# Value pages in the key tiles: two in a row behind every fourth contraction step, in place of one behind every second

## The chip, the cores and the metric

The kernel runs on 8 cores of one Trainium2 chip. All cores run the same program, each on its own block of prompt rows and its own sample. The metric is the time of the slowest core in microseconds (us), median over several runs.

## The reference, cut to what matters

A two-layer decoder trunk is applied to a prompt of 1024 tokens and to 8 samples of 4 new tokens each. Layer 0 is a pooling mixer. Layer 1 is attention with forget gates:

```
s = q . k / sqrt(64) + c[query] - c[key]      (16 heads of 64)
p = softmax(s);  o = sum over keys of p * v
```

For a sample the keys and values are 4096 past rows, held in 32 pages of 128 rows in a pool in HBM and found by a page table, and 4 new rows. The part of the work that matters here is the last sum of the samples: `o += p[page] @ v[page]` for 32 value pages, all 16 heads.

## The kernel before, in words

Each core computes layer 0 for the whole prompt it needs (1032 columns, in three blocks of 344, 344 and 340), and layer 1 for its own 128 prompt rows and its own sample. Every weight product is done as three products of split operands (high x high, high x low, low x high). The order of the work is written out by hand for each engine, and each engine has one program of its own; semaphores tie them. Five engine programs matter.

TensorE (PE) goes through the list of weight chunks in order. The last ones before the attention heads are the eight key chunks. `key_tile` (line 1016) computes one key tile: 8 contraction steps (`row_step`, whose products are recorded at line 823), 9 products each. From key tile 2 on (`PAGES_FROM`) it puts value pages between the steps: `sample_page(p)` (line 1001) waits until page p is in its buffer and does four products side by side, each on 32 columns of the array (line 1010), into PSUM bank 7; then it counts up `pe_pv`. Key tile f takes pages 4(f-2) to 4(f-2)+3, so tiles 2 to 7 hold pages 0 to 23. Tile 2 also has three turns (transposes) of the samples' probabilities, `sample_turn`, behind steps 1, 3 and 5 (line 998), needed by pages 8 and up. Then come the heads of the prompt (`scores`, `head_scores`, lines 1098 to 1106), two at a time. Pages 24 to 31 are put there, two in a row in each of the first four rounds (line 1207); in round 0 they stand behind the score products of heads 0 and 1.

GpSimd (POOL) gathers the value pages with indirect DMAs (`page_rows`, line 622, recorded at line 635), 512 KB each, in the order of the pages. A buffer is filled again once the page that it held is done (`pe_pv`), so page 5 waits for page 0, and so on. The buffers of the last pages are these (`page_slots`, line 164): pages 15, 20, 23 and 29 share one, 16, 21, 24 and 30 another, 19, 22 and 25 a third. Pages 26, 27 and 28 have buffers of their own, free once the last key tile is done. Between the gathers POOL forms the low parts of the key chunks (line 567), one for each key tile.

SP issues the plain DMAs. When the last key tile is done, it issues a chunk of the output weights, the outputs of the values (lines 545 and 546) and of the keys (line 549) and four further chunks (line 508).

VectorE (DVE) copies each key tile out of PSUM (line 1638). Behind key tile 6 it waits for page 18 and then writes `st_all` (line 1642), which uses buffer space of pages.

ScalarE (ACT) forms the high parts of weights, copies the turned probabilities out (line 747) and does the exponentials.

Of the kernel before, what the change touches and what calls it, by code (L numbers as in the profile page):

```python
# [42 lines left out]
PAGES_FROM, PAGES_A_TILE, PAGES_A_HEAD = 2, 4, 2  # L43
# [182 lines left out]
def build(nc, x_t, state_t, weights, small_w, b_forget, consts, pad, cache_k, cache_v, cache_logf, pages, pages_gu,  # L226
# [3 lines left out]
    with ExitStack() as ctx:  # L230
# [253 lines left out]
        def turned_rows(o):  # L484

            return s_sb[:, 2 * o:2 * o + 2, :, :].rearrange("p u h k -> p (u h k)").rearrange("p (g c q) -> p g c q", g=4, q=NQ)
# [314 lines left out]
        def tensor_program(pe):  # L801
            def tile_start(key):
                half, n = TILE[key]
                if n:

                    pe.wait_ge(tile_free[half], n)
                if key in (("v", 1, "t", 0), ("ft",)):
                    own = [m for c, m in OWN_TILE.items() if c[0] != "w" and own_bank(c) // 3 == half]
                    pe.wait_ge(own_free, max(own) + 1)
                return half  # L810
# [18 lines left out]
            def row_step(half, n, high, low, nk, k, at=0, step=P):  # L829

                c, s = slice(at + step * k, at + step * k + P), SLOT[n]
                return three([half_ps(half)[:, b, 0:width] for b, (_, width) in enumerate(BLOCKS)], w_hi[s][:, c], w_lo[s][:, c],
                             rows(high, k), rows(low, k), k == 0, k == nk - 1)
# [157 lines left out]
            def sample_turn(o):  # L991

                if o == 0:
                    pe.wait_ge(act_e, 2)
                else:
                    pe.wait_ge(act_st, o)
                for i in range(4):
                    mm = nc.tensor.transpose(aux[:, P * i:P * i + P], s_sb[:, 2 * o + i // 2, i % 2, :], ident)
                mm.then_inc(pe_st, 1)

            def sample_page(p):
                if p % TURN_PAGES == 0:
                    pe.wait_ge(act_st, p // TURN_PAGES + 1)
                if p == 0:

                    pe.wait_ge(dve_s, QUADS)
                pe.wait_ge(v_full[PAGE_SLOT[p]], 16 * (PAGE_TURN[p] + 1))
                for j in range(4):
                    c = 8 * (2 * (p // 4 % 2) + j // 2) + 4 * (j % 2)
                    mm = nc.tensor.matmul(b7[32 * j:32 * j + 16, 0:256],  # L1010
                                          turned_rows(p // 8)[:, p % 4, c:c + 4, :].rearrange("p c q -> p (c q)"),
                                          v_pg[PAGE_SLOT[p]][:, 256 * j:256 * j + 256], start=p == 0, stop=p == PAGES - 1,
                                          tile_position=(0, 32 * j))
                mm.then_inc(pe_pv, 1)

            def key_tile(key, n, f):

                half = tile_start(key)
                for k in range(KT):
                    mm = row_step(half, n, h_hi, h_lo, KT, k)  # L1020
                    if k == KT - 1:
                        mm.then_inc(tile_done[half], 1)
                    if f == PAGES_FROM and k in (1, 3, 5):
                        sample_turn((k + 1) // 2)
                    if f >= PAGES_FROM and k % 2:
                        sample_page(PAGES_A_TILE * (f - PAGES_FROM) + k // 2)
                if f == PAGES_FROM - 1:
                    sample_turn(0)

# [7 lines left out]
            for n, c in enumerate(CH):  # L1037
# [33 lines left out]
                elif kind == "o":  # L1071
                    for j in range(4):
                        row_tile(c + (j,), n, y_hi, y_lo, 2, lambda k: pe.wait_ge(dve_y, 4 * g + 2 * (i // 2) + k + 1),
                                 P * j, 512)
                elif c == ("v", 0, 0):
                    first_values()
                    norm_spread(1, ("v", 0, "t", 1))
                    value_tile(g, 2)
                elif kind == "v" and g and i == 0:
                    for j in range(3):  # L1080
                        value_tile(g, j)
                        if (g, j) == (1, 0):
                            forget_back()
                        elif (g, j) == (1, 1):
                            sample_decay_rows()
                        elif g:
                            unit_scores(3 * g + j - 5)
                elif kind in "qg":
                    own_tile(c, n, lambda k: own_rows[:, :, T * k + SEQ - P:T * k + SEQ + NQ])
                elif kind == "k":  # L1090
                    key_tile(c, n, i)
                    if i == 0:
                        unit_scores(QUADS - 1)
# [795 lines left out]
```

## Time and profile before

| | |
|---|---|
| median of 3 runs | 1057.24 us (1056.87 to 1059.18) |
| profiled execution | 1056.46 us |
| its span on the slowest core, core 4 | 1054.7 us |
| spans of all cores | 1044.5 to 1054.7 us |
| PE busy | 1008.4 us, 96% of the span |
| DVE, POOL, ACT busy | 54%, 30%, 19% |
| key tiles with pages (line 823 and 1010) | about 865 to 952 us |
| page products, line 1010 | 256 records, 379 ns each, four side by side |
| copy of a key tile out of PSUM, DVE line 1638 | 1.23 us |
| copy of a turn's result, ACT line 747 | 0.59 us |
| idle times of PE in the head stage, 957 to 1030 us | 0.24 to 1.20 us each, at a granted clock of 1.00 |
| gathers of value pages, line 635 | 32, POOL holds each 0.94 us |

The profile is of one execution. The timeline merges instructions of one kind: start in us, length in us, engine, line, what it writes and reads, and how many. The length of a merged row runs to the modelled end of its last product; the difference between the starts of two rows tells how long the engine was held. An "x8" page row is one page (four products of two passes), an "x16" row two pages.

### The profile page before, as it was taken

The page shows a single profiled execution, that of the slowest core. Times are in us where ns is not written, and L with a number is a line of the kernel's source. Part 1 is how long each engine was busy: PE and PEld are TensorE (multiplying, and loading weights), DVE is VectorE, ACT ScalarE, POOL GpSimd, SP SyncE. Part 2 cuts the span into 40 slices and gives each one's busy share as a digit, 9 for nine tenths or more (in the row PEclk, how much of TensorE's full clock was granted, in tenths as well). Part 3 has the DMA queues.
Part 4 walks back from the last instruction along what each step waited for, and adds up shares of the span by engine and source line. Part 5 has one row for each costly group of instructions (what it writes and reads, how often), then busy time and mean ns, then how long its engine had stood idle before and what let it go on. Part 6 is the DMA issues. An engine that isn't in the chain of part 4 may idle for free.

```text
span 1054.7 us, 16219 instructions; the slowest of 8 cores (1044.5 to 1054.7 us)
## 1 busy us (share of the span) xinstructions
PE 1008.4 (96%) x7258; PEld 954.4 (90%) x7258; DVE 572.3 (54%) x801; ACT 204.2 (19%) x259; POOL 313.9 (30%) x178
## 2 busy tenths in 40 slices
PE   6999999999999999999999999986999999999987
PEld 6999999999999999999999998976999898884556
DVE  6798335473336583336694338679466520015675
ACT  7211111011111001111002115243000020003542
POOL 1312122112122113122213125464444514423211
PEclk9999999999999999999999999998999999999999
DMA  8112021011121111021012022084277714548010
GB/s 255 43 46 61 31 80 41 30 50 51 30 80 41 31 50 51 30 79 42 30 37 64 31 58 67 19 259 141 81 238 242 240 62 157 184 159 249 32 41 21
DMA packets 29023, 93.29 MB, mean 88 GB/s; under 512 B 3413, under 2 KB 5749, under 8 KB 28794
## 3 DMA queue, kind: packets, MB, share of 16 engines
q1 hardware_dynamic: 19482, 58.40, 17.7%
q0 software_dynamic: 9328, 33.84, 10.0%
q8 instruction: 57, 0.93, 0.3%
q14 instruction: 12, 0.10, 0.0%
q10 hardware_dynamic: 144, 0.02, 0.0%
HBM read 90.04 MB, written 2.20 MB: 87 GB/s over the span
## 4 chain that ended last, share of the span: by engine, by line
PE 86%; DVE 10%; DMA 1%; issue 1%; ACT 1%; SPq 0%; DVEq 0%
PE ps L823 64%; PE ps L923 3%; PE ps L924 3%; PE ps L925 3%; PE ps L838 2%; PE ps L878 2%; PE ps L1098 2%; PE ps L1010 2%; PE ps L987 2%; DMA w_raw<-in_weights 1%; DVE pp_nm L1673 1%; PE ps L1141 1%; PE ps L1106 1%; DVE hl L1265 1%; DVE x L1379 1%
## 5 line engine op out<-in xcount | busy, mean ns | idle before, releaser
L567 POOL TENSOR_TENSOR w_lo<-w_raw,w_hi 128x1024 fp32r<-128x1024 f32 (+2 forms) x98 | 225.4, 2309 | 581.7 <-ACT w_hi L655 581.5
L823 PE MATMUL ps<-hl,w_hi 128*128 128x344 f32 (+1 forms) x1824 | 341.0, 322 | 0.8 <-DVE u_sb L1329 0.7
L823 PEld LDWEIGHTS ps<-hl,w_hi 128*128 128x128 f32 x1824 | 296.1, 189 | 12.0 <-issue 12.0
L823 PE MATMUL ps<-hl,w_lo 128*128 128x344 f32 x912 | 193.6, 320 | 0.0
L655 ACT CAST w_hi<-w_raw 128x1024 fp32r<-128x1024 f32 (+2 forms) x105 | 101.5, 973 | 447.3 <-DMA w_raw<-in_weights 446.8
L823 PEld LDWEIGHTS ps<-hl,w_lo 128*128 128x128 f32 x912 | 153.1, 188 | 0.0
L1379 DVE TENSOR_TENSOR x<-x,ps 128x1032 f32<-128x1032 f32 x64 | 78.6, 1228 | 67.2 <-PE ps L823 66.6
L823 PE MATMUL ps<-y_hi,w_hi 128*128 128x344 f32 (+1 forms) x384 | 81.7, 321 | 3.3 <-DVE x L1379 1.8
L823 PE MATMUL ps<-y_lo,w_hi 128*128 128x344 f32 (+1 forms) x384 | 81.1, 320 | 0.0
L823 PE MATMUL ps<-y_hi,w_lo 128*128 128x344 f32 (+1 forms) x384 | 81.0, 319 | 0.0
L923 PE MATMUL ps<-w_hi,hl 128*128 128x256 f32 (+1 forms) x240 | 69.3, 289 | 7.6 <-DVE z_t L1572 7.2
L924 PE MATMUL ps<-w_lo,hl 128*128 128x256 f32 (+1 forms) x240 | 68.4, 285 | 0.0
L823 PEld LDWEIGHTS ps<-y_hi,w_hi 128*128 128x128 f32 x384 | 63.6, 188 | 5.2 <-DVE x L1379 3.4
L925 PE MATMUL ps<-w_hi,hl 128*128 128x256 f32 (+1 forms) x240 | 68.2, 284 | 0.0
L1360 DVE TENSOR_TENSOR t<-ps,r_bc 128x1032 f32<-128x1032 f32 x16 | 19.7, 1232 | 85.4 <-PE ps L823 85.4
L823 PEld LDWEIGHTS ps<-y_hi,w_lo 128*128 128x128 f32 x384 | 64.1, 188 | 0.0
L698 ACT ACTIVATE t<-t 128x1032 f32<-128x1032 f32 x16 | 17.1, 1067 | 242.3 <-DVE t L1360 242.3
L823 PEld LDWEIGHTS ps<-y_lo,w_hi 128*128 128x128 f32 x384 | 63.9, 188 | 0.0
L1638 DVE TENSOR_TENSOR k_all<-ps,r_bc 128x1032 f32<-128x1032 f32 x8 | 9.8, 1228 | 85.4 <-PE ps L823 85.4
L923 PEld LDWEIGHTS ps<-w_hi,hl 128*128 128x128 f32 x240 | 46.1, 192 | 9.1 <-issue 8.6
L1366 DVE SCALAR_TENSOR_TENSOR t<-ps,par,t 128x1032 f32<-128x1032 f32 x16 | 20.7, 1293 | 61.3 <-PE ps L823 60.1
L635 POOL DMA_INDIRECT v_pg<-in_cache_v,v_idx x32 | 30.0, 938 | 59.1 <-PE ps L1010 36.0
(236 smaller groups left out, 1407.4 us busy)
## 6 DMA issues: line engine op xcount, KB each, us to landing
w_raw<-in_weights SPq DMA_DIRECT2D x86, 512.0 KB, 6.8
x<-in_x_t SPq DMA_DIRECT2D x8, 516.0 KB, 12.4
w_raw<-in_weights SPq DMA_DIRECT2D x16, 256.0 KB
s_sb<-decay SPq DMA_DIRECT2D x1, 1024.0 KB, 8.9
w_raw<-in_weights SPq DMA_DIRECT2D x2, 408.0 KB
out_k<-k_all SPq DMA_DIRECT2D x1, 528.0 KB, 19.1
out_y<-out_g SPq DMA_DIRECT2D x2, 264.0 KB, 2.4
k_raw<-in_cache_k,k_idx POOLq DMA_INDIRECT x32
```

The source lines that it names most:

```text
L567: nc.gpsimd.tensor_tensor(w_lo[s][:, 0:width], w_raw[s][:, 0:width], w_hi[s][:, 0:width].bitcast(F32), ALU.subtract).then_inc(pool_wl, 1)
L635: pool.indirect_dma_start(v_pg[at][:, :], None, v_rows, bass.IndirectOffsetOnAxis(ap=v_idx[:, p:p + 1], axis=0)).then_inc(v_full[at], 16)
L655: nc.scalar.copy(w_hi[s][:, 0:width], w_raw[s][:, 0:width]).then_inc(act_wh, 1)
L823: mm = nc.tensor.matmul(out, w, a[b], start=first and i == 0, stop=last and i == 2)
L838: mm = nc.tensor.matmul(half_ps(half)[:, b, 0:width], w, rows[b], start=first, stop=last)
L878: mm = nc.tensor.matmul(ps[:, own_bank(key), 0:2 * OWN].rearrange("p (h t) -> p h t", h=2), w[:, c], both(k), start=k == 0 and w is w_hi[s ...
L923: nc.tensor.matmul(out, high, w_hi[s][:, c], start=k == 0, stop=False)
L924: nc.tensor.matmul(out, high, w_lo[s][:, c], start=False, stop=False)
L925: mm = nc.tensor.matmul(out, low, w_hi[s][:, c], start=False, stop=k == KT - 1)
L987: mm = nc.tensor.matmul(b7[32 * cg:32 * cg + 32, PAGE * hh:PAGE * hh + PAGE], q_bd[:, i, :], kt[:, i, :], start=j == 0, stop=j == 3, tile_ ...
L1010: mm = nc.tensor.matmul(b7[32 * j:32 * j + 16, 0:256], turned_rows(p // 8)[:, p % 4, c:c + 4, :].rearrange("p c q -> p (c q)"), v_pg[PAGE_ ...
L1379: freed(V.tensor_tensor(row, row, half_ps(TILE[key][0]), ALU.add), key)
```

## The change

In `key_tile` the pages are no longer put one behind each odd step (1, 3, 5, 7) but two behind steps 3 and 7. The pages of a tile, their order, their buffers and the turns in tile 2 stay as they are.

```diff
@@ -1022,8 +1022,9 @@
                         mm.then_inc(tile_done[half], 1)
                     if f == PAGES_FROM and k in (1, 3, 5):
                         sample_turn((k + 1) // 2)
-                    if f >= PAGES_FROM and k % 2:
-                        sample_page(PAGES_A_TILE * (f - PAGES_FROM) + k // 2)
+                    if f >= PAGES_FROM and k % 4 == 3:
+                        for p in range(k // 2 - 1, k // 2 + 1):
+                            sample_page(PAGES_A_TILE * (f - PAGES_FROM) + p)
                 if f == PAGES_FROM - 1:
                     sample_turn(0)
```

## Rows read from the trace of the kernel before

**Rows 1.** The page: its first line and the chain that ended last.

```profile
span 1054.7 us, 16219 instructions; the slowest of 8 cores (1044.5 to 1054.7 us)
...
PE 86%; DVE 10%; DMA 1%; issue 1%; ACT 1%; SPq 0%; DVEq 0%
PE ps L823 64%; PE ps L923 3%; PE ps L924 3%; PE ps L925 3%; PE ps L838 2%; PE ps L878 2%; PE ps L1098 2%; PE ps L1010 2%; PE ps L987 2%; DMA w_raw<-in_weights 1%; DVE pp_nm L1673 1%; PE ps L1141 1%; PE ps L1106 1%; DVE hl L1265 1%; DVE x L1379 1%
```

**Rows 2.** Spans and granted clock of all cores: the second slowest.

```profile
core 5: 1051.4 us, clock 0.993
```

**Rows 3.** Timeline of PE (start, length, engine, line): a step without pages, key tile 2.

```profile
866.27 1.11 PE L823 MATMUL ps<-hl,w_hi 128*128 128x344 f32 x6
...
867.70 0.60 PE L998 MATMUL ps<-con,s_sb 128*128 128x128 f32 x4
```

**Rows 4.** Timeline of PE: two steps and one page, key tile 3.

```profile
880.38 1.21 PE L823 MATMUL ps<-hl,w_hi 128*128 128x344 f32 x6
...
881.91 1.11 PE L823 MATMUL ps<-hl,w_hi 128*128 128x344 f32 x6
...
883.42 0.62 PE L1010 MATMUL ps<-v_pg,s_sb 128*16 128x256 f32 x8
883.97 1.21 PE L823 MATMUL ps<-hl,w_hi 128*128 128x344 f32 x6
```

**Rows 5.** Timeline of PE: page 23, then pages 24 to 27 in pairs.

```profile
951.36 0.63 PE L1010 MATMUL ps<-v_pg,s_sb 128*16 128x256 f32 x8
...
958.02 1.04 PE L1010 MATMUL ps<-v_pg,s_sb 128*16 128x256 f32 x16
...
965.82 1.06 PE L1010 MATMUL ps<-v_pg,s_sb 128*16 128x256 f32 x16
966.81 1.09 PE L1141 MATMUL ps<-con,p_p 128*128 128x128 f32 x8
```

**Rows 6.** Timelines of PE and POOL: page 20; gathers of pages 23, 26, 27.

```profile
940.64 0.62 PE L1010 MATMUL ps<-v_pg,s_sb 128*16 128x256 f32 x8
...
941.57 0.94 POOL L635 DMA_INDIRECT v_pg<-in_cache_v,v_idx  x1 [2.65 <-PE ps L1010]
...
951.71 0.93 POOL L635 DMA_INDIRECT v_pg<-in_cache_v,v_idx  x1 [2.05 <-PE ps L823]
952.94 0.94 POOL L635 DMA_INDIRECT v_pg<-in_cache_v,v_idx  x1 [0.30 <-issue]
```

**Rows 7.** Line 635 alone: landing of core 4's gathers issued 889.6 to 948.7 us.

```profile
DMA to landing us min/median/max: 4.4/4.9/5.9
```

**Rows 8.** The same: pages 26 and 27, cores 0 to 3; page 27, core 4.

```profile
DMA to landing us min/median/max: 10.0/10.6/11.2
DMA to landing us min/median/max: 8.2/8.7/9.3
DMA to landing us min/median/max: 9.0/9.3/9.7
DMA to landing us min/median/max: 7.6/8.0/8.3
DMA to landing us min/median/max: 10.1/10.1/10.1
```

**Rows 9.** DMA queues (packets, MB, share of 16 engines): 954 to 957, 957 to 960 us.

```profile
q1 hardware_dynamic: 201, 0.75, 84.1%
q0 software_dynamic: 25, 0.10, 8.8%
...
q0 software_dynamic: 210, 0.79, 77.6%
```

**Rows 10.** Busy times by stretch, core 4: PE, PEld, DVE, ACT, POOL, then PEclk.

```profile
836.00:838.00 2.00, 0.76 (x7) 0.37 (x7) 0.00 (x0) 0.00 (x0) 1.70 (x2) 1.00 0.99 250
838.00:840.00 2.00, 1.91 (x7) 1.75 (x8) 0.62 (x3) 0.00 (x0) 0.06 (x1) 0.51 1.00 285
840.00:842.00 2.00, 2.00 (x10) 2.00 (x9) 2.00 (x3) 0.00 (x0) 0.00 (x0) 0.64 1.01 373
```

## Prediction of the time after

> **What bounds the kernel now.** I read the page first. Its chain of waits lies with TensorE for 86% of the span, and two thirds of it is one line, the contraction step of the row products [rows 1]. So whatever TensorE does in the key stage goes straight into the time, and so does any wait it meets there. The slowest core is core 4; the next one ends 3.3 us earlier (1054.7 against 1051.4) [rows 1, 2], so core 4's path is the one to count. The timeline of TensorE then gives the price of a value page where it stands, and the timeline of POOL with the landing times of its gathers shows how early each page has to be asked for.
>
> Names: T10 and T11 are the moments at which the pairs of pages 20 and 21, and 22 and 23, start in the changed kernel. In the kernel before, pages 20 and 23 start at 940.64 and 951.36 us [rows 5, 6], 10.72 us for three pages, so one page with its two contraction steps takes 3.573 us.
>
> **What the pairing saves.** A contraction step between no pages takes 1.43 us (866.27 to 867.70) [rows 3]; I take 1.42 each for two of them, a hundredth less than this one, as starts are rounded to it. A step just behind a page takes 1.53 us (880.38 to 881.91), the step just ahead of one 1.51 (881.91 to 883.42), and the page holds TensorE 0.55 us (883.42 to 883.97) [rows 4]. So a page costs 0.55 and some 0.10 on either side. Two pages in a row exist in the head stage: from 965.82 to 966.81, 0.99 us for both [rows 5]. The second page of a pair therefore costs 0.44, not 0.55.
>
> Four steps and two pages after the change: 1.53 + 1.42 + 1.42 + 1.51 + 0.99 = 6.87 us. Before: 2 x 3.573 = 7.15. That is 0.28 a pair. Key tiles 2 to 7 hold 24 pages, 12 pairs: 3.3 us. The bounds: at least the 0.11 of the page itself, if the edges of the steps stay as they are (1.3 us in all), at most 0.11 + 0.10 + 0.10 = 0.31 a pair (3.7 us). Nothing covers these steps, so all of it is on the path. I take 3.3, since both kinds of step have rows of their own. In tile 2 the three turns of the probabilities stay behind steps 1, 3 and 5; they lose the page behind them in two places of three, and their own count does not change, so I book the tile like the others. The waits that ride on them keep their cover: the turns now stand 2.8 us apart instead of 4.0, and ScalarE's copy in between takes 0.59.
>
> **What it moves: the release of pages.** The first page of each pair now runs two steps later, right ahead of its partner. POOL's gathers (line 635) wait for the page that held the buffer before. POOL starts one 0.93 us after the page that frees it starts (page 20 at 940.64, gather of page 23 at 941.57) [rows 6]. For nearly all pages the buffer is freed two pairs or more ahead of its use, 13.7 us less at most 1.4 us for the release, and the gathers of this stage land 4.4 to 5.9 us after their issue [rows 7]; those are covered. POOL's own queue is covered too: the residues of the key chunks stand ahead of the gathers as before and wait for ScalarE, not for pages. VectorE's wait for page 18 ahead of st_all falls 0.9 us behind the start of that pair, while VectorE still copies the tile out of PSUM for 1.2 us: no cost. SP waits only for the key tiles and the last page: nothing moves there. Three pages have short leads.
>
> Page 23 takes its buffer from page 20, one pair earlier. Its gather starts at T10 + 0.93, it is wanted at T10 + 6.87 + 0.44 = T10 + 7.31: 6.4 us for a landing of 4.4 to 5.9. Covered, with 0.5 us to spare at the worst row.
>
> Page 24 takes its buffer from page 21, and is wanted behind four score products; its gather follows that of page 23 by 1.24 us and has over 11 us: covered.
>
> Page 25 takes its buffer from page 22, which now runs behind the last step of the last key tile, not four steps ahead. Before, its gather went out 2.6 us ahead of that end, clear of the traffic that it lets loose. Now it starts at T11 + 0.93. It is wanted when? Page 23 starts at 951.36 and page 24 at 958.02; less the 0.55 of the single page that leaves 6.11 us of score products [rows 4, 5]. So page 24 comes at T11 + 0.99 + 6.11 = T11 + 7.10 and page 25 at T11 + 7.53. The gather has 6.6 us.
>
> In that stretch a gather takes longer. At the end of the last key tile SP issues a weight chunk, the value output, the key output and four more chunks. Before, the gathers of pages 26 and 27 were issued 0.35 and 1.58 us behind that end (951.71 and 952.94 against 951.36) [rows 5, 6], and they landed after 10.0 and 11.2, 8.2 and 9.3, 9.0 and 9.7, 7.6 and 8.3 us on cores 0 to 3; on core 4 page 27 took 10.1 [rows 8]. The new gather, at + 0.93, stands between the two in time. If it lands when page 26's did (8.0 to 10.4 behind T11, mean 9.1), it takes 8.1 and TensorE waits 1.5; read as between the two rows of each core it takes 9.2 and TensorE waits 2.6. I take the middle, 8.7: a wait of **2.1 us**, with bounds 0.4 (a landing of 7.0: the earliest landing moment, core 3's) and 3.9 (10.5: core 4's row a little over). Queued behind page 25 on TensorE are the scores of head 2, the turn of head 0 and everything after, and none of that had slack to give: in the next round VectorE and ScalarE wait for TensorE. So the wait lands in the time whole. Page 26 now goes out at T11 + 2.17, in page 27's old place but 0.6 us later, so by its rows it lands at T11 + 10.5 to 13.4; page 27 follows by up to 2.4 us, as on core 0 before, at 15.8. They are wanted at 965.82 - 951.36 - 0.55 + 0.99 = 14.9 and 15.3 behind T11, and the wait at page 25 gives them 2 us more: no second wait.
>
> **The sum.** 3.3 - 2.1 = 1.2 us less. The profiled execution took 1056.46 us, its span 1054.7; the median of the runs is 1057.24, 0.8 above. 1.2 off the median gives **1056.0 us**.
>
> **Rivals.**
> *Full gain (0.27).* The gather of page 25 is not slow where it now stands, TensorE never waits, and the time is 1057.24 - 3.3 = 1053.9. For it: page 25's gather is alone in POOL's queue, where page 26 stood behind one that was just ending. Against it: in the stretch 954 to 957 us, where its data would move, the hardware queue of SP took 84.1% of the DMA engines' time and POOL's queue 8.8%, and only in 957 to 960 did POOL's queue move its 0.79 MB at 77.6% [rows 9]. By that last row a gather's 0.52 MB takes 2.0 us at 77.6%, and would take 3 at half the engines' time; if both queues had an equal part from the start, 4.9 + 1 = 5.9 us is under 6.6: no wait. The Trainium skill (DMA: Bandwidth & Descriptors, Queues, rings and completion order) says that each DMA engine goes round its queues packet by packet, which would make this rival's equal parts the rule; the trace does not agree in that one stretch (25 packets against 201).
> *The wait drops the clock (0.08): slower.* The granted clock fell to 0.51 and 0.64 in 838 to 842 us, right after a stretch in which TensorE was busy 0.76 of 2.00 us [rows 10]; that cost 2 x 0.49 + 2 x 0.36 = 1.7 us. A wait of 2 to 4 us at page 25 could do the same. With the longest wait, 3.9, it gives 3.9 + 1.7 - 3.3 = 2.3 us more: 1059.5. It decides the sign from a wait of 1.6 us on, if the clock falls. Against it: the fall followed on products with gaps among them for over 3 us, and waits of up to 1.2 us in the head stage left the clock at 1.00.
> *Page 23 waits as well (0.06).* If the gathers of 23 and 24, now 1.24 us apart, hinder each other beyond the 5.9 us of the rows, up to 1 us is added: 1057.0.
> *The edges of the steps don't shrink (0.07).* The pairing gives only 1.3 us, the wait is there: 1058.0. This also stands for the change not doing what it says, with the page's drain paid by each page alone; the 0.99 us for two speaks against it.
>
> **How the numbers follow.** Forecast 0.52, with its own range 1054.6 to 1057.6 (waits of 1.0 to 3.9 us at a saving of 3.3 to 3.7). The full gain is the only other case of weight, so the range reaches to it, and above to short of the clock case: **1053.7 to 1058.7**. About 0.2% of the time, 2.1 us, is what a measurement can tell from none. Faster than that: 0.27, and 0.04 of the forecast where the wait stays under 1.2 us, 0.31. Slower: the clock case, 0.08. Within: 0.61.
>
> **What would show it.** In the timeline of the changed kernel: groups of 16 page products every 6.87 us (right), a pair at 0.99; steps between unpaired edges at 1.42. In the waits, a new one of TensorE's page line for DMA, once, of about 2 us, ahead of page 25; its absence and a span 3 us shorter is the full gain. A landing of page 25's gather of 8 to 9 us. Granted clock at 1.00 in the stretch behind it. The forecast is wrong if page 25's gather lands under 6.6 us, if any other page waits, or if a pair saves under 0.2.

## The result

The changed kernel is slower. Its median is 1064.25 us over 11 runs against 1057.24 us before; the ratio of the two is 1.0071, 95% interval 1.0052 to 1.0091, so 5.5 to 9.6 us more. 1056.0 us was forecast, with a range that ended at 1058.7. Three of the 11 runs of each kernel fell into a slower state, in which the cores of one die or both show a lower granted clock; the medians are of all runs, the ratios and intervals, here and below, of the others.

The page of the changed kernel, profiled on core 3 (first line, the granted clock in 40 slices, the chain that ended last):

```profile
span 1062.5 us, 16219 instructions; the slowest of 8 cores (1050.3 to 1062.5 us)
...
PEclk9999999999999999999999999998999999996999
...
PE 86%; DVE 9%; DMA 3%; issue 1%; ACT 1%; POOL 0%; SPq 0%; DVEq 0%
```

Against [rows 1] two things are new: the DMA share of the chain went from 1% to 3%, and the 37th slice of the clock, 956 to 983 us, stands at 6, where the page of before had a 9.

The pairs themselves do what was worked out. The timeline of PE in key tile 6:

```profile
933.85 1.06 PE L1010 MATMUL ps<-v_pg,s_sb 128*16 128x256 f32 x16
934.84 1.21 PE L823 MATMUL ps<-hl,w_hi 128*128 128x344 f32 x6
...
936.35 1.11 PE L823 MATMUL ps<-hl,w_hi 128*128 128x344 f32 x6
...
937.77 1.11 PE L823 MATMUL ps<-hl,w_hi 128*128 128x344 f32 x6
...
939.18 1.10 PE L823 MATMUL ps<-hl,w_hi 128*128 128x344 f32 x6
...
940.68 0.62 PE L1010 MATMUL ps<-v_pg,s_sb 128*16 128x256 f32 x8
```

The pair holds the engine 0.99 us, the steps take 1.51, 1.42, 1.41 and 1.50, and the next pair starts 6.83 us behind this one. Over ten pairs, from 879.05 to 947.55 us, it is 6.85 from one to the next. Before, two pages with their four steps took 7.15 us [rows 5, 6]. That is 0.30 a pair and 3.6 us for twelve.

The loss comes behind the last key tile. The same timeline, from pages 22 and 23 to the pair of pages 28 and 29 (the bracket is the idle time before a row and what ended it):

```profile
947.55 1.06 PE L1010 MATMUL ps<-v_pg,s_sb 128*16 128x256 f32 x16
948.53 1.12 PE L1099 MATMUL ps<-k_all,q_t 64*128 64x512 f32 x2
...
954.65 0.61 PE L1010 MATMUL ps<-v_pg,s_sb 128*16 128x256 f32 x8
958.63 1.05 PE L1010 MATMUL ps<-v_pg,s_sb 128*16 128x256 f32 x8 [3.38 <-DMA v_pg<-in_cache_v,v_idx]
959.62 2.07 PE L1099 MATMUL ps<-k_all,q_t 64*128 64x512 f32 x2
...
972.30 1.91 PE L1010 MATMUL ps<-v_pg,s_sb 128*16 128x256 f32 x16
...
983.36 1.06 PE L1010 MATMUL ps<-v_pg,s_sb 128*16 128x256 f32 x16
```

Pages 24 and 25 no longer stand together: TensorE sat idle for 3.38 us until page 25 had landed. The products behind it are slow, until 975.7 us: a score product's row has a length of 2.07 us where it had 1.12 before the wait, and page 25 alone 1.05 where page 24 had 0.61. From page 25 to page 26 it is 13.67 us, against 965.82 - (958.02 + 0.44) = 7.36 before [rows 5]. The busy times by stretch show why (after the stretch and its length come the busy times of PE, PEld, DVE, ACT and POOL with their instructions, then the granted clock):

```profile
954.00:956.00 2.00, 1.26 (x27) 0.47 (x26) 1.84 (x3) 0.09 (x1) 0.24 (x1) 1.00 0.94 187
956.00:958.00 2.00, 0.00 (x0) 0.00 (x0) 1.76 (x11) 1.20 (x2) 0.94 (x1) 1.00 0.82 187
958.00:960.00 2.00, 1.36 (x9) 0.53 (x10) 1.25 (x5) 0.76 (x5) 0.00 (x0) 0.65 1.05 273
960.00:962.00 2.00, 2.00 (x3) 0.40 (x2) 0.00 (x0) 0.00 (x0) 0.00 (x0) 0.50 1.01 256
...
972.00:974.00 2.00, 2.00 (x17) 0.49 (x16) 0.00 (x0) 0.00 (x0) 0.34 (x1) 0.50 1.02 260
```

On this core the clock was at 1.00 (2.4 GHz) until the wait, fell to 0.50 (1.2 GHz) as it ended and stayed there past 974 us, though the engine was busy all the time. On the other six cores that lost it the fall came between 0.7 us ahead of the start of page 25 and 2.2 us behind it. In the kernel before, every core has 1.00 in each of these stretches.

The bill of core 3: from the start of the last pair of the key stage to that of the pair of pages 28 and 29 it is 983.36 - 947.55 = 35.81 us. Before it was 23.9 us from page 23 to that pair (975.27 against 951.36 on core 4), and the second page of the pair adds 0.44: 24.35. So 11.5 us are lost: 958.63 - 954.65 - 0.44 = 3.5 in the wait and 7.9 in the clock. By the same count the eight cores lose 8.2, 10.2, 1.6, 11.5, 9.5, 8.4, 10.5 and 6.3 us, against a gain of 3.6 each. Core 2, with the smallest loss, is the telling one: it waited 1.38 us and kept its clock. Core 4 waited hardly longer, 1.52 us, and lost it. Page 25 on core 2 with the score product behind it, then the same on core 4:

```profile
956.36 0.62 PE L1010 MATMUL ps<-v_pg,s_sb 128*16 128x256 f32 x8 [1.38 <-DMA v_pg<-in_cache_v,v_idx]
956.92 1.12 PE L1099 MATMUL ps<-k_all,q_t 64*128 64x512 f32 x2
```

```profile
948.81 1.05 PE L1010 MATMUL ps<-v_pg,s_sb 128*16 128x256 f32 x8 [1.52 <-DMA v_pg<-in_cache_v,v_idx]
949.79 2.07 PE L1099 MATMUL ps<-k_all,q_t 64*128 64x512 f32 x2
```

The seven others idled 1.52 to 3.58 us, and all of them ran at 0.50 for a while behind it.

### The profile page after: what moved, and what is told of

It reads as the page before. It is cut to its first block, busy times and chain, and to the rows that moved or that the text cites. A ratio compares the mean times of both kernels' runs of the same rounds, so it can differ in the third digit from the quotient of the medians.

```text
span 1062.5 us, 16219 instructions; the slowest of 8 cores (1050.3 to 1062.5 us)
## 1 busy us (share of the span) xinstructions
PE 1012.2 (95%) x7258; PEld 957.4 (90%) x7258; DVE 569.8 (54%) x801; ACT 204.2 (19%) x259; POOL 314.8 (30%) x178
## 4 chain that ended last, share of the span: by engine, by line
PE 86%; DVE 9%; DMA 3%; issue 1%; ACT 1%; POOL 0%; SPq 0%; DVEq 0%
PE ps L823 63%; PE ps L923 3%; PE ps L924 3%; PE ps L925 3%; PE ps L838 2%; PE ps L878 2%; PE ps L1099 2%; DMA w_raw<-in_weights 2%; PE ps L987 2%; PE ps L1010 2%; DVE pp_nm L1674 1%; PE ps L1142 1%; DMA v_pg<-in_cache_v,v_idx 1%; DVE hl L1266 1%; PE ps L1107 1%
```

## The experiments

The theory after this reading: page 25's gather goes out behind the end of the key stage, into SP's traffic, and lands late; the wait costs 1.4 to 3.6 us, and the clock that falls with it costs up to 8 more. The rivals: the pairs themselves make the loss; the head's products are slow for a reason other than the wait; the gather is late by its place in POOL's queue.

**Pairs in tiles 2 to 6 alone, and pairs in tile 7 alone.**

```diff
-                    if f >= PAGES_FROM and k % 4 == 3:
+                    if f >= PAGES_FROM and (f < KT - 1) and k % 4 == 3:
                         for p in range(k // 2 - 1, k // 2 + 1):
                             sample_page(PAGES_A_TILE * (f - PAGES_FROM) + p)
+                    if f >= PAGES_FROM and not (f < KT - 1) and k % 2:
+                        sample_page(PAGES_A_TILE * (f - PAGES_FROM) + k // 2)
```

The second kernel has `(f == KT - 1)` in the place of `(f < KT - 1)`.

> Pairs in key tiles 2 to 6, one page behind every second step in tile 7 as before. Theory (the loss is page 25's late gather: its wait of 1.6 to 3.8 us in the head stage, and the granted clock at its lower level behind it): page 22 is done four steps ahead of the last tile's end again, so no wait at page 25, clock 1.00, and 10 pairs at 0.28 us give 2.8 us less than before, ratio 0.9973. Rival (the pairs themselves cost the clock or the step times): the loss stays for 10 of 12 pairs, some 6 us more than before.

> Only key tile 7 has pairs, tiles 2 to 6 as before. Theory of the late gather: the wait at page 25 and the low clock behind it are there in full, 0.6 us are saved: 6 to 9 us more than before, ratio 1.006 to 1.009. Rival (the pairs themselves): two pairs of twelve, about 1 us more.

Pairs in tiles 2 to 6: ratio to before 0.9969, interval 0.9952 to 0.9986, with 0.9973 expected. TensorE waits for no page on any core, and the clock is at 1.00 through the head stage. Its timeline has page 23 alone again and pages 24 and 25 together, on core 0:

```profile
948.52 0.62 PE L1010 MATMUL ps<-v_pg,s_sb 128*16 128x256 f32 x8
...
955.17 1.04 PE L1010 MATMUL ps<-v_pg,s_sb 128*16 128x256 f32 x16
```

Pairs in tile 7 alone: 1064.44 and 1065.91 us, against a median of 1055.36 for before in the same batch, some 9 to 11 more, where 6 to 9 were expected; two runs give no interval. The timeline of its slowest core, core 1:

```profile
956.50 0.61 PE L1010 MATMUL ps<-v_pg,s_sb 128*16 128x256 f32 x8
960.24 1.05 PE L1010 MATMUL ps<-v_pg,s_sb 128*16 128x256 f32 x8 [3.13 <-DMA v_pg<-in_cache_v,v_idx]
973.90 1.91 PE L1010 MATMUL ps<-v_pg,s_sb 128*16 128x256 f32 x16
```

Nearly the wait of core 3 above (3.38) and its 13.67 us to page 26, with two pairs of the twelve. All eight cores wait, 1.37 to 3.13 us, and all lose their clock. The shortest wait, on core 0, is no longer than the one that left the clock alone on core 2 of the changed kernel:

```profile
957.22 0.96 PE L1010 MATMUL ps<-v_pg,s_sb 128*16 128x256 f32 x8 [1.37 <-DMA v_pg<-in_cache_v,v_idx]
```

 So ten pairs bring the gain, and the two of the last tile bring all of the loss. The rival that the pairs as such make the loss falls.

**No pairs, page 25's gather made late.**

```diff
-                for p in range(PAGES_A_TILE):
+                for p in (1, 0, 2, 3) if f == KT - 1 else range(PAGES_A_TILE):
                     page_rows(5 + PAGES_A_TILE * (f - PAGES_FROM) + p)
```

> The kernel before, no pairs; only the gather of page 25 is issued behind that of page 26, thus behind the end of the last key tile. Theory: landing about 8 to 11 us after an issue 1.6 us behind that end, wanted 7.1 us behind it, so a wait of 3 to 5 us at page 25, and the clock falls behind it: 8 to 12 us more than before, ratio 1.008 to 1.012. Rival (the loss needs the pairs): the wait alone, 3 to 5 us more, at a clock of 1.00; or nothing.

Ratio 1.011, interval 1.009 to 1.0131, in the expected band. On its slowest core, core 1:

```profile
952.46 0.61 PE L1010 MATMUL ps<-v_pg,s_sb 128*16 128x256 f32 x8
959.64 1.05 PE L1010 MATMUL ps<-v_pg,s_sb 128*16 128x256 f32 x8 [6.57 <-DMA v_pg<-in_cache_v,v_idx]
```

The waits were longer than expected, 3.57 to 6.57 us, as the gather also stands behind page 26's, and the clock fell on all eight cores. The late gather alone, in a kernel whose TensorE program is that of before, makes the loss.

**The wait filled with work, and the same work behind it.** 14 products of 128 rows by 512 columns into a PSUM bank that nobody reads (`FILL` is 14), ahead of page 25 in the one kernel, behind it in the other, where the three lines stand below `sample_page(p)`:

```diff
                 for p in pages_beside(f):
+                    if p == TILE_PAGES + 1:
+                        for i in range(FILL):
+                            nc.tensor.matmul(turn_a[:, :], st_all[:, 0, :], ckq[:, 0:512], start=True, stop=True)
                     sample_page(p)
```

> The changed kernel with 14 extra products of 128 rows by 512 columns into an unused PSUM bank ahead of page 25, about 3.1 us of TensorE work whose result nobody reads. Theory (the wait costs little, the clock that falls in it costs most): TensorE works through the time of the wait, the granted clock stays at 1.00, and only the delay of 3.1 to 3.8 us against 3.3 us of gain is left: within 1 us of before, ratio 1.000. Rival (the clock falls for another reason, or the products behind page 25 are slow by themselves): as slow as the changed kernel or slower, ratio 1.007 or more.

> The changed kernel with the same 14 extra products of 128 rows by 512 columns (result read by nobody), this time behind page 25. The wait ahead of page 25 stays, 1.4 to 3.6 us. Theory (how long the clock stays at the lower level is decided by the work that follows; dense products over all 128 rows bring it back as the key steps did in the kernel before at 838 to 842 us, the head's products with 64 rows do not): the clock is back at 1.00 inside or right behind the extra products, within 5 us of page 25, and all head products run at full speed. Rival (the low clock lasts its 7 to 17 us whatever follows): the extra products take 6 us at half speed and the head's products behind them are slow as in the changed kernel.

Ahead of page 25: ratio 1.0014, interval 0.9993 to 1.0035. On its slowest core, core 3:

```profile
959.12 0.61 PE L1011 MATMUL ps<-v_pg,s_sb 128*16 128x256 f32 x8
959.66 3.53 PE L1212 MATMUL ps<-ckq,st_all 128*128 128x512 f32 x14
963.12 0.62 PE L1011 MATMUL ps<-v_pg,s_sb 128*16 128x256 f32 x8
```

There is no idle time ahead of page 25, the clock is at 1.00 in the head stage of all cores, and page 25 comes as late as on core 3 of the changed kernel (4.00 us behind page 24, 3.98 there). The extra products take 3.5 us, where 3.1 were expected. The same delay without the fall of the clock costs 3.56 us, which the 3.6 us of the pairs just pay. This parts the two terms: a wait as long as that of core 3 costs what the pairs bring, and what the changed kernel loses beyond that (1.0071 against 1.0014) is the clock.

Behind page 25 there is one execution, whose time (1061.99 us) says little by itself; its slowest core, core 5, first in the timeline, then by stretches:

```profile
959.18 0.62 PE L1011 MATMUL ps<-v_pg,s_sb 128*16 128x256 f32 x8 [3.58 <-DMA v_pg<-in_cache_v,v_idx]
959.73 5.04 PE L1213 MATMUL ps<-ckq,st_all 128*128 128x512 f32 x14
964.70 1.12 PE L1100 MATMUL ps<-k_all,q_t 64*128 64x512 f32 x2
```

```profile
960.00:962.00 2.00, 2.00 (x5) 1.55 (x6) 0.00 (x0) 0.00 (x0) 0.00 (x0) 0.50 0.90 246
962.00:964.00 2.00, 2.00 (x8) 1.60 (x7) 0.00 (x0) 0.00 (x0) 0.00 (x0) 0.72 1.04 240
964.00:966.00 2.00, 2.00 (x7) 0.78 (x5) 0.00 (x0) 0.00 (x0) 0.00 (x0) 1.00 1.04 339
```

The wait is there, the clock falls, and it is back at 1.00 before the extra products end, 4 us behind the start of page 25; the score products behind them have their 1.12 us. Five cores lost the clock (waits of 2.30 to 4.12 us) and had it back 3.7 to 6.0 us behind the start of page 25, on three of them later than the 5 expected: there the extra products ran almost wholly at half speed (5.6 to 5.8 us), near the 6 of the rival, but the head's products behind them did not. On the three others (waits of 1.10, 1.54 and 2.30 us) the clock didn't fall at all. With the head's own products behind page 25 (scores of 64 rows, short transposes) the seven cores of the changed kernel had the clock back 8.0 to 17.6 us behind its start, and the sixteen cores of the two kernels above that lost it too, those with pairs in tile 7 alone and with the late gather, 7.9 to 18.0 us behind it (these moments are read from the granted clock in stretches of 1 us). So what follows the wait decides how long the clock stays down. Whether it is 8 us or 18 with the head's own products does not go by the wait: in the changed kernel core 7 waited 2.92 us and had it back after 8.0, core 4 waited 1.52 and had it back after 17.0. What decides that stays open.

The Trainium skill (TensorE: Matmul & The Clock Gate, Part 1: The HAM clock gate) says that the throttled clock is the default and that activity releases it. The runs agree, and they show besides that an engine which the profile has as fully busy (2.00 of 2.00 us) can stay at the lower level.

**SP's traffic held back.**

```diff
                 if CH[n] == ("w", 0, 1):
+                    sp.wait_ge(pe_pv, TILE_PAGES + 2)
```

> The changed kernel, all 12 pairs; SP issues the outputs of values and keys and the four further weight chunks only once page 25 is done. Theory (page 25's gather is late because it goes out into SP's traffic at the end of the key stage): with only one weight chunk beside it, it lands in 5 to 6.5 us where 6.6 are to be had, no wait or one of a few tenths, clock 1.00, and the whole gain of the pairs is left: 3 us less than before, ratio 0.997. Rival (the gather is late by its place in POOL's own queue, ahead of four more gathers, whatever SP does): the wait of 1.5 us and more and the low clock stay, ratio 1.005 or more.

Ratio 0.9952, interval 0.9934 to 0.9969. Of cores 4 to 7 of the profiled execution, three don't wait for page 25, and core 4 does for 0.58 us, at a clock of 1.00:

```profile
952.93 0.61 PE L1011 MATMUL ps<-v_pg,s_sb 128*16 128x256 f32 x8
954.12 0.62 PE L1011 MATMUL ps<-v_pg,s_sb 128*16 128x256 f32 x8 [0.58 <-DMA v_pg<-in_cache_v,v_idx]
```

Its gather went out at 946.76 us with the same four gathers behind it in POOL's queue, and was there some 7.3 us later where it took 8.3 to 9.7 on cores 4 to 7 of the changed kernel; on the three cores without a wait it was there within 6.6. So the wait goes with SP's outputs and chunks, and the rival that POOL's own queue makes it whatever SP does falls. That POOL's queue adds nothing is not shown: the 7.3 us of core 4 are over the 6.5 expected and over the 4.4 to 5.9 of [rows 7], and one weight chunk and four gathers still stand beside it. The gain is somewhat over the 3.3 us of the pairs, which lie at the end of the interval; what makes up the rest stays open.

**The last tile's pairs two steps earlier.**

```diff
-                    if f >= PAGES_FROM and k % 4 == 3:
-                        for p in range(k // 2 - 1, k // 2 + 1):
+                    if f >= PAGES_FROM and k % 4 == (3 if f < KT - 1 else 1):
+                        for p in range(2 * (k // 4), 2 * (k // 4) + 2):
```

> The changed kernel, but in key tile 7 the pairs stand behind steps 1 and 5. Page 22 is done two steps, 2.8 us, ahead of the end of the tile: page 25's gather goes out 1.9 us ahead of it and has 9.4 us in place of 6.6. Theory of the late gather: it lands within that, no wait, clock 1.00, 3 us less than before, ratio 0.997. Rival (the next nearest lead becomes short: page 23's of 6.4 us, or page 25's gather lands after 10 us even so): a wait ahead of one of the two and the low clock behind it.

Ratio 0.9973, interval 0.9955 to 0.9991, as expected. No wait on any core. All twelve pairs are kept, and the sign of the change is turned by some 3 us of lead for one gather.

**Four pages in a row in tiles 2 to 6, single ones in tile 7.**

```diff
-                    if f >= PAGES_FROM and k % 4 == 3:
-                        for p in range(k // 2 - 1, k // 2 + 1):
-                            sample_page(PAGES_A_TILE * (f - PAGES_FROM) + p)
+                    if f >= PAGES_FROM and f < KT - 1 and k == KT - 1:
+                        for p in range(PAGES_A_TILE):
+                            sample_page(PAGES_A_TILE * (f - PAGES_FROM) + p)
+                    if f == KT - 1 and k % 2:
+                        sample_page(PAGES_A_TILE * (f - PAGES_FROM) + k // 2)
```

> Four pages in a row behind the last step of key tiles 2 to 6, one behind every second step in tile 7 as in the kernel before. If a page behind a page costs 0.44 us and the edges of the steps are paid once for four, a tile takes 13.4 us in place of 14.3: 5 x 0.86 = 4.3 us less than before, ratio 0.996, some 1.5 us less than pairs in the same tiles. Page 21's gather then waits for page 16 at the end of tile 6 and has 7.5 us for a landing of 5 to 6. Rival: four pages at once free their buffers at once, the gathers land in a burst (up to 8 us), and one of pages 21 to 23 waits: the low clock follows, ratio 1.005.

Two of its page groups in the timeline of PE, core 6, one key tile apart:

```profile
902.53 1.92 PE L1010 MATMUL ps<-v_pg,s_sb 128*16 128x256 f32 x32
904.38 1.22 PE L823 MATMUL ps<-hl,w_hi 128*128 128x344 f32 x6
...
915.93 1.92 PE L1010 MATMUL ps<-v_pg,s_sb 128*16 128x256 f32 x32
```

Four pages hold the engine 1.85 us, and a tile takes 13.40 us, as worked out. Ratio 0.995, interval 0.9934 to 0.9966: 5.3 us less than before (3.6 to 7.0), where 4.3 were expected, so this version beats both kernels. That it also beats the pairs in the same tiles is not shown: their 0.9969 was measured in another batch, and the intervals overlap. No page waits.

## Why the prediction was wrong

*The saving of the pairs* held: 6.85 us from pair to pair where 6.87 was worked out, 0.30 a pair where 0.28 was booked, and ten pairs alone brought 3.3 us of a time of 1055 (1.5 to 5.1 by the interval) where 2.8 were expected of them.

*The leads* held. POOL started page 25's gather 0.93 us behind the pair (948.48 against 947.55), page 24 came 7.10 us behind it, and no page waited but page 25. One reading of the prediction, which the first expectation repeats, was wrong without changing the count: page 22 had stood two steps ahead of the end of the last tile, not four. The 2.6 us that its gather went out ahead of that end is right, as it was worked out from rows.

*The wait at page 25* held in its place and nearly in its size. Line 635 alone, page 25's gather, one row for each of cores 4, 5, 6 and 7 (the time from issue to landing):

```profile
DMA to landing us min/median/max: 8.3/8.3/8.3
DMA to landing us min/median/max: 8.7/8.7/8.7
DMA to landing us min/median/max: 9.5/9.5/9.5
DMA to landing us min/median/max: 9.7/9.7/9.7
```

The landing that was taken is 8.7 us. On cores 0 to 3, where the trace has no landing, page 25 starts 8.2 to 10.4 us behind the issue of its gather. The eight idle times run from 1.38 to 3.58 us, mean 2.5, where 2.1 was taken, within bounds of 0.4 and 3.9.

The rival of equal parts for the two DMA queues, with its landing of 5.9 us, falls, and with it the full gain. On core 4 the gather went out at 940.50 us. The queues (packets, MB, share of 16 engines) in 942 to 944 us, then in 944 to 946:

```profile
q1 hardware_dynamic: 193, 0.71, 92.4%
...
q0 software_dynamic: 95, 0.39, 78.4%
q1 hardware_dynamic: 53, 0.15, 19.1%
```

In the first stretch POOL's queue (q0) moved nothing, in the second it had the larger part: there were no equal parts from the start. The Trainium skill (DMA: Bandwidth & Descriptors, Queues, rings and completion order) speaks of turns, packet by packet, between the queues that an engine has work for. Whether POOL's queue had work ready in the first stretch the trace does not show, so it decides neither for nor against that rule, and neither did the one stretch in which the prediction said that the trace does not agree with it.

*The step that failed* is the sentence "So the wait lands in the time whole", with nothing put beside it: the forecast let the wait cost its own length and gave the fall of the clock a chance of 0.08. Seven cores of eight had that fall, from idle times of 1.52 us up. The mechanism stood there as a rival, and there its price was wrong too. It was read from 838 to 842 us [rows 10], where the engine went on with dense key steps and the clock was back within 4 us, and 1.7 us was carried over to a place where the head's own products follow. There the clock stayed down for 7 to 17 us and cost up to 7.9 us. With the wait of core 3 and its real price that rival gives 3.5 + 7.9 - 3.6 = 7.8 us more, and 7.0 were measured between the medians. The argument against it, that idle times of up to 1.2 us in the head stage had left the clock alone, was true of those and said nothing of 2 us. Core 4 lost the clock after 1.52 us, and with pairs in tile 7 alone a core lost it after 1.37: the idle times that seemed safe lay just below those that are not.

*The metric's part* was missed as well: the wait was taken as a middle over the cores, while the time is that of the slowest one, and with a cost that leaps from 1.6 us on one core to 11.5 us on another it is the worst core that counts. A small slip did not matter: from the stated waits (1.0 to 3.9 us) and savings (3.3 to 3.7) the forecast's own range comes to 1054.5 to 1057.8, not 1054.6 to 1057.6.

## What to carry to other kernels

Before work is moved later, look at which buffers it frees, and compare the new lead of each transfer with landings measured in the stretch in which it will then fly, not with those of the stretch it comes from. A wait on TensorE is priced with the clock: its own length, plus about half of the time for which the lower clock lasts, read from what follows at that very place and not from elsewhere in the kernel. Here the gain of the grouping stayed when the last group was moved two steps ahead, or left single.

## What the runs showed of the hardware

Four products side by side on 32 columns each hold the array 0.55 us among full-array products and 0.44 behind products of their own kind; the steps on either side of a change of form take 0.1 us longer, and four pages in a row (1.85 us) follow the same count. An idle time of TensorE of 1.37 us in the head stage was followed by the halving of the granted clock on one core (pairs in tile 7 alone), and one of 1.38 was not on another (core 2 of the changed kernel); with the extra products right behind them, idle times of 1.54 and 2.30 us left the clock alone on two cores, while 2.30 did not on a third. So the length of the wait alone does not decide it, and what does stays open. Once down, the clock came back 3.7 to 6.0 us behind the start of page 25 with the extra products there, and 7.9 to 18.0 us with the head's own. A busy share of 2.00 in 2.00 us does not mean that the clock is at its upper level.
